# Four raw and five split weight slots in place of six and four, splits four units ahead

**Profiler page.** How to read it: one execution, slowest core, us unless ns; L and a number is a source line. 1 busy time by engine, 2 the same in 40 slices (tenths; PEclk the granted TensorE clock), 3 DMA queues, 4 the chain that set the end, 5 groups by cost and what they waited for, 6 DMA issues and landing times.

```text
span 669.4 us, 9625 instructions; the slowest of 8 cores (665.2 to 669.4 us)
## 1 busy us (share of the span) xinstructions
PE 629.7 (94%) x2916; PEld 512.5 (77%) x2916; DVE 519.7 (78%) x473; ACT 472.7 (71%) x514; POOL 25.3 (4%) x43
## 2 busy tenths in 40 slices
PE   0899999988999999999999899999999999999994
PEld 0678888866787887888877788887788788788873
DVE  1689778877888378978788787887888738898784
ACT  3397777777877368767777987777877727977763
POOL 3200000010100010000000000000010000000000
PEclk9999999999999999999999999999999999999999
DMA  8969999999999769999999999999998966999980
GB/s 219 341 221 329 344 338 345 341 318 328 344 308 329 265 180 329 323 346 337 347 337 326 323 337 338 332 342 344 332 338 304 320 239 221 319 328 345 342 297 27
DMA packets 29856, 206.16 MB, mean 308 GB/s; under 512 B 3722, under 2 KB 3850, under 8 KB 5488
## 3 DMA queue, kind: packets, MB, share of 16 engines
q1 hardware_dynamic: 28032, 199.23, 88.8%
q0 software_dynamic: 1776, 6.31, 3.1%
HBM read 204.41 MB, written 1.12 MB: 307 GB/s over the span
## 4 chain that ended last, share of the span: by engine, by line
PE 71%; DMA 12%; ACT 7%; issue 5%; DVE 4%; ACTq 0%; SPq 0%; DVEq 0%
PE psum L764 21%; PE psum L768 21%; PE psum L765 21%; DMA raw<-in_weights 12%; PE psum L776 3%; PE psum L935 2%; PE psum L922 2%; ACT w_hi L460 2%; DVE w_lo L617 2%; ACT w_hi L457 2%; DVE w_lo L622 1%; PE psum L895 1%; ACT L516 1%; ACT gate L516 1%; DVE hidden L669 0%
## 5 line engine op out<-in xcount | busy, mean ns | idle before, releaser
L617 DVE TENSOR_TENSOR w_lo<-raw,w_hi 128x2048 fp32r<-128x2048 f32 x172 | 389.0, 2284 | 9.2 <-ACT w_hi L460 8.9
L460 ACT ACTIVATE w_hi<-raw 128x2048 fp32r<-128x2048 f32 x172 | 328.1, 1917 | 62.9 <-DMA raw<-in_weights 41.2
L764 PE MATMUL psum<-w_hi,x_hi 128*128 128x512 f32 x448 | 180.8, 404 | 3.1 <-DVE x_lo L622 1.9
L765 PE MATMUL psum<-w_hi,x_lo 128*128 128x512 f32 x448 | 175.1, 391 | 0.0
L768 PE MATMUL psum<-w_lo,x_hi 128*128 128x512 f32 x448 | 120.1, 390 | 0.3 <-DVE w_lo L617 0.3
L764 PEld LDWEIGHTS psum<-w_hi,x_hi 128*128 128x128 f32 x448 | 84.1, 188 | 23.7 <-issue 7.3
L768 PEld LDWEIGHTS psum<-w_lo,x_hi 128*128 128x128 f32 x448 | 84.0, 188 | 18.5 <-issue 0.7
L765 PEld LDWEIGHTS psum<-w_hi,x_lo 128*128 128x128 f32 x448 | 84.3, 188 | 16.2
L764 PE MATMUL psum<-w_hi,y_hi 128*128 128x512 f32 x240 | 94.6, 394 | 0.6 <-DVE y_lo L622 0.4
L765 PE MATMUL psum<-w_hi,y_lo 128*128 128x512 f32 x240 | 93.5, 390 | 0.0
L768 PE MATMUL psum<-w_lo,y_hi 128*128 128x512 f32 x240 | 74.0, 389 | 0.0
(11 more groups left out here) (102 smaller groups left out, 397.7 us busy)
## 6 DMA issues: line engine op xcount, KB each, us to landing
raw<-in_weights SPq DMA_DIRECT2D x188, 1024.0 KB, 11.0
cache_t<-in_cache_k_t POOLq DMA_DIRECT2D x2, 1024.0 KB, 11.9
rows_in<-in_cache_v POOLq DMA_DIRECT2D x2, 1024.0 KB, 15.5
rows_in<-in_mem_t SPq DMA_DIRECT2D x2, 512.0 KB, 9.4
pool_w<-in_pool_w POOLq DMA_DIRECT2D x2, 256.0 KB, 8.7
x<-in_x SPq DMA_DIRECT2D x1, 448.0 KB, 12.4
cache_t<-in_final_norm POOLq DMA_DIRECT2D x1, 448.0 KB, 3.6
out_y<-qp SPq DMA_DIRECT2D x2, 224.0 KB, 2.5
```

The lines of the kernel that those rows point to most:

```text
L460: last = act.activation(w_hi[:, i % N_SPLIT, :], raw[:, i % N_RAW, :], ACT.Copy)
L617: last = dve.tensor_tensor(w_lo[:, i % N_SPLIT, :], raw[:, i % N_RAW, :], w_hi[:, i % N_SPLIT, :].bitcast(f32), ALU.subtract)
L764: pe.matmul(out, a_hi, hi[:, cols], start=first, stop=False)
L765: pe.matmul(out, a_lo, hi[:, cols], start=False, stop=False)
```

**Old kernel.**

| what | value |
|---|---|
| time, median of 3 runs | 670.38 us |
| profiled execution | 670.89 us, span of its slowest core 669.4 us |
| PE (TensorE) busy | 629.7 us (94%) |
| DVE (VectorE) busy | 519.7 us (78%) |
| ACT (ScalarE) busy | 472.7 us (71%) |
| weights' queue | 199.23 MB, 88.8% of the 16 engines' span |
| chain that ended last | PE 71%, DMA 12%, ACT 7%, issue 5%, DVE 4% |
| ACT idle before `w_hi` (L460) | 62.9 us, most of it (41.2) until weights landed |
| all cores | 665.2 to 669.4 us, clock 0.993 to 0.998 |

**Computes.**

```python
def layer(x, l, conv_prefix, pool_prefix, pos0, mk, mv):
    x = x + 0.5 * swiglu_ffn(rms_norm(x, ffn_norm[l, 0]), ffn_w_in[l, 0], ffn_w_out[l, 0])
    mix, conv_state, pool_state = token_mix(rms_norm(x, mix_norm[l]), conv_prefix, pool_prefix, pos0,
                                            mix_w_in[l], conv_w[l], pool_w[l], pool_scale[l], mix_w_out[l])
    x = x + mix
    x = x + cross_attend(rms_norm(x, xattn_norm[l]), mk, mv, xattn_wq[l], xattn_wo[l])
    x = x + 0.5 * swiglu_ffn(rms_norm(x, ffn_norm[l, 1]), ffn_w_in[l, 1], ffn_w_out[l, 1])
    return x, conv_state, pool_state

def swiglu_ffn(h, w_in, w_out):
    g, u = jnp.split(h @ w_in, 2, axis=-1)
    return (jax.nn.silu(g) * u) @ w_out
```

**Patch.** It sets three constants. `N_RAW`, the raw slots, goes from six to four; `N_SPLIT`, the split slots (a high and a low part each, so twice the size of a raw slot), from four to five; `AHEAD` from three to four. The memory taken is the same, 112 KB per partition. No instruction is added or taken away.

```diff
 UNIT = 2048
-N_RAW, N_SPLIT = 6, 4
-AHEAD = 3
+N_RAW, N_SPLIT = 4, 5
+AHEAD = 4
```

**Forecast.** The kernel was taken to alternate between TensorE, in the attention stages, and the weight transfers. Losses of 8.5 + 6 + 3 less 2 us gave 15.5 us, so 685 us was predicted, range 674 to 698.

**After the run.** Slower: a run takes 7.2% more time than it did.

| kernel | median, us | ratio to before | 95% interval |
|---|---|---|---|
| before | 670.37 | 1 | |
| four raw, five split slots, lead of four | 725.76 (lowest 718.21) | 1.0723 | 1.0692 to 1.0754 |

The change made the kernel 7.2% slower, about 48 us. In one run of the kernel before and two of the changed one a die ran at a lower clock, and the ratio leaves these out; the other two of the changed kernel took 718.21 and 718.82 us, 718.5 on average.

A forecast was written before the change was run, and what follows sets the result against it.

The forecast's parts named there:

- the term for the loop of a raw slot: Transfer, splits and gate hold a raw slot some 11.5 us, 2.9 us per unit over four slots; 3 us lost in gaps.
- The store behind which the transfers stop: At the start and two attention stages, a smaller store makes transfers resume one unit later, about 8.5 us lost in all.
- Gates behind the fourth unit ahead: ScalarE's gate and transposed copies wait for a later unit, up to 3 us at three places, about 6 us lost.
- the 2 us credited for the longer lead: Where TensorE waited for splits after a norm, the longer lead gives back about 2 us.
- The way to the other side: Longer lead removes TensorE's waits at block starts, transfers keep pace with four slots: near 671 us; within 2% had 0.43.

**Why the prediction was wrong.**

The prediction said 685 us, with 674 to 698 for the range. The kernel became 7.2% slower: 718.5 us against 670.4.

**The main cause is the number of raw slots.** With raw slots cut from six to four and nothing else changed, the kernel took 725.2 us against 671.3, a ratio of 1.0805, where the whole change gave 1.0723. With five raw slots alone it took 684.9 us. Four slots do not keep enough transfers in flight: in the feed-forward stretch from 280 to 340 us the weights came at 316 GB/s in place of 343, which is 3.32 us per unit of 1 MB in place of 3.06, with 2.4 transfers in flight. When the weights were streamed by themselves, two in flight gave 309 GB/s and three gave 349.

**The step that failed is the term for the loop of a raw slot.** It was put together rightly: the slot is held for the transfer, the high split, a gate or copy, and the low split, and freed only then. It said some 11.5 us over four slots (its parts add up to 11.2), 2.9 us per unit, just under the 3.04 us of a transfer, and 3 us of loss in all. The parts on the engines were right: 1.92 + 1 + 2.28 = 5.2 us, and in the changed kernel a unit of that stretch was split 5.1 us after it had landed. The transfer was not. The prediction put it at 6.0 us, the shortest landing seen in the trace of before, where the median was 11.0. With the transfers streamed by themselves, a unit landed in 5.0 us alone, 6.8 with two in flight, 9.2 with three and 12.2 with four. A landing of 6.0 us hence belongs to a queue that does not run at its full rate. The right sum for the full rate is 9.2 + 5.2 = 14.4 us; over 3.06 us per unit that wants 4.7 slots. Five slots did reach the full rate in the stretch from 280 to 340 us (342 GB/s), four did not. What four settle at is 4 x 3.32 = 13.3 us for the loop, of which the measured median to landing was 8.1, and 5.2 remain for the slot's time on the engines (5.1 by measurement).

The excess of 0.26 us per unit, over the 188 units, would be 49 us. That this estimate meets the measured 48 is in part luck, since the loop does not bind everywhere. By the end of each unit's low split (median of the eight cores) the changed kernel lagged 7.4 us at the 13th unit and 43.1 at the last, 0.20 us per unit between them. The 7.4 us fell at the start, where the four slots stayed full and the transfers ran at 172 GB/s from 20 to 40 us, against 264 before. Shortening the low split by leaving three quarters of it out brought the changed kernel from a ratio of 1.0723 to 1.0386, and the kernel with six raw slots only to 0.994: the hold of a slot costs time with four slots and hardly any with six.

**The store behind which the transfers stop (8.5 us).** The prediction counted the raw slots and the units split ahead of TensorE, 6 + 2 before and 4 + 3 after, and took the transfers to resume one unit later, by 2.7 to 3 us, at the start and at two attention stages. At the attention stages the traces bear the count out. In the first one the transfers of the kernel before stopped ahead of the 65th unit, which was issued 11.6 us after the one before it; the changed kernel stopped ahead of the 64th, four raw slots alone ahead of the 63rd, five raw slots alone ahead of the 64th, and five raw and five split slots with a lead of four ahead of the 65th. The second stage shows the same steps, and all eight cores do alike. At the start the count was wrong. There the transfers resumed at about 37 us with the ninth unit in the kernel before, with the seventh in both kernels with four raw slots and with the eighth in both with five, whatever the lead. The start hence cost two units, not one: an estimate of 6 us at 3.06 us each, beside a lag of 7.4 us at the 13th unit. What the stops at the attention stages cost was not isolated; the lag grew by 5.0 us through the first and not at all through the second.

With five raw slots the feed-forward rate was full and yet 13 us were lost. One unit at the start is about 3 us of it; the stops at the attention stages are one candidate for the rest, and units with gains, whose low split takes four pieces of about 0.75 us, are another. With five raw slots, five split slots and the lead of four the transfers stopped at the attention stages where they did in the kernel before, and that kernel (which leaves out the low part of the memory rows to make room) was still 1.7% slower. So most of that loss has another cause, and which one stays open.

**Gates behind the fourth unit ahead (6 us).** The prediction had ScalarE's gates and copies wait for the unit four ahead in place of three, up to 3 us at three places. At the first gate the wait is there: the gate began at 54.09 us in the changed kernel and at 49.31 us with four raw slots and a lead of three, 4.8 us apart. The first scores came 2.0 us later for the longer lead with four raw slots and 3.5 us later with five, which is no more than the cores of one run differ. In the total it does not show. At four raw slots the longer lead with its fifth split slot came out about 5 us ahead, at five raw slots by 1.0173 against 1.0198, which is no difference beyond the intervals. As the cause of the outcome it falls. The sign of the 2 us credited for the longer lead was right for the two together at four slots; what the lead and the split slot do each alone was not measured.

**The way to the other side.** It said that transfers might keep pace with four slots, and that the time would then stay near 671 us. They did not: 316 GB/s in place of 343.

Beside the main cause, TensorE's clock fell at places where TensorE had run dry. The changed kernel around the first gate (us, then busy time of PE, PEld, DVE, ACT and POOL, the granted clock, DMA share, GB/s):

```profile
45.00:50.00 5.00, 1.57 (x7) 0.95 (x6) 2.98 (x2) 1.91 (x1) 0.00 (x0) 1.00 1.02 297
50.00:55.00 5.00, 0.00 (x0) 0.00 (x0) 1.47 (x2) 4.10 (x4) 0.00 (x0) 0.61 0.98 338
55.00:60.00 5.00, 4.63 (x12) 3.74 (x13) 5.00 (x5) 3.90 (x4) 0.00 (x0) 0.50 0.92 288
```

TensorE stood idle for 8.81 us; the granted clock fell in that time and was 0.50, the 1.2 GHz level, in the stretch that followed, and its matmuls came 0.43 us apart in place of 0.23. Over the whole span the mean clock of that core was 0.978 against 0.998 on the slowest core before; 0.020 of 717 us is 14 us, an upper bound by estimate for what the lower clock can have added to the 48. How much of it did is not shown. With the raw slots cut to four and nothing else changed the slowest core had a mean clock of 0.969, so the lower clock comes with the shortage of weights.

**What to carry to other kernels.**

Count the slots of a streaming buffer as (landing at the full rate + time held by its readers) / (time per unit at the full rate), and take the landing from a stretch in which the queue runs full, never the shortest one in the trace: here (9.2 + 5.2) / 3.06 = 4.7, so four slots starve. Five reached the full rate in the stretch looked at and still lost 2% over the kernel, so a slot more than the count says is worth having. A landing that grows shorter in a slower kernel is a sign of starvation, not of faster transfers. Slots further down the line do not make up for raw ones, since the raw slot is what a transfer has to have before it can start: here a fifth split slot and a longer lead gave back about 5 us of 54.

**What the runs showed of the hardware.**

With 1 MB transfers and all eight cores streaming, one in flight at a time moved 218 GB/s, two 309, and three to six 340 to 349 in stretches of 20 us. The DMA share read 0.63 with one and 0.97 with two, so a share near 1 does not mean the full rate; the bytes do. The Trainium skill, DMA: Bandwidth & Descriptors, Specifications, gives a limit of about 358 GB/s of HBM bandwidth per core; the traces stay below it, with 343 in the kernel's full stretch and 349 at most in the stream. For one transfer alone the Trainium skill, SBUF — State Buffer, The DMA setup-cost knee, fits about 2 us plus the bytes over 436 GB/s. An estimate by that page for 1 MB is 4.4 us; the median measured here with one in flight is 5.0 us, somewhat longer.
